# Gathering expert rows with one fp32 product, spreading gates by transposes, and moving one modulation panel

### Which function is being tuned?

```python
for i in range(DEPTH):                       # 4 layers
    mp = _adaln(c_ctx[None, None, :], w_ada[i], b_ada[i])   # shift, scale, gate, twice
    ms = _adaln(c[:, None, :], w_ada[i], b_ada[i])
    ...                                      # mixer of layer i
    xp = xp + mp[2] * yp                     # gated residual add
    xs = xs + ms[2] * ys
    hp = _modulate(_rmsnorm(xp, norm2[i]), mp[3], mp[4])
    hs = _modulate(_rmsnorm(xs, norm2[i]), ms[3], ms[4])
    xp = xp + mp[5] * _moe(hp, *moe_args)
    xs = xs + ms[5] * _moe(hs, *moe_args)

def _moe(h, ...):                            # top-1 group, top-2 experts in it
    ...
    hg = jnp.einsum('td,edf->tef', t, w_gate)
    hu = jnp.einsum('td,edf->tef', t, w_up)
    act = jax.nn.silu(hg) * hu * gates[:, :, None]
    y = jnp.einsum('tef,efd->td', act, w_down)
```

### What does the change do?

The tokens are kept once, in float32 (`htok`), with `P` in float32; the gather is one float32 product for each tile and half instead of two fp32r products. VectorE's six subtractions a layer (`low_part`) and its waits on stored caches and states go away, and the gather waits for ScalarE's copies. The spreading of the gates in layers 0 and 1 uses `PE.transpose` in place of `PE.matmul`. `WOVEN` grows by one: one panel's load and product move from the pooling layer to the end of layer 0's attention.

```diff
-    Pm = keep("P", [2, TILES, SLOTS], R)
+    Pm = keep("P", [2, TILES, SLOTS])
...
-    (hlo, hhi), _ = region(("h_lo", [TILES, D], R), ("h_hi", [TILES, D], R), start=mix0)
+    (_, htok), _ = region(("unused3", [TILES, D]), ("h_tokens", [TILES, D]), start=mix0)
...
-    WOVEN = STATIC_ADA - 5
+    WOVEN = STATIC_ADA - 4
...
         for q in range(4):
-            last = PE.matmul(ps[bank][:, q * 128:(q + 1) * 128],
-                             mods[:, v * KD + 4 * half + q, c:c + 1].broadcast_to([128, 128]), ident,
-                             start=True, stop=True)
+            last = PE.transpose(ps[bank][:, q * 128:(q + 1) * 128],
+                                mods[:, v * KD + 4 * half + q, c:c + 1].broadcast_to([128, 128]), ident)
...
-                if l == 0 and 3 * (i - 3) + t < 5:
+                if l == 0:
                     pe_static_product(pe, 26 + 3 * (i - 3) + t)
...
     def pe_gather(pe, j, half, signal):
         for t in range(TILES):
-            for n, part in enumerate((hhi, hlo)):
-                last = PE.matmul(ps[half][:], Pm[:, j, t, :], part[:, t, half * 512:half * 512 + 512],
-                                 start=t == 0 and n == 0, stop=t == TILES - 1 and n == 1)
+            last = PE.matmul(ps[half][:], Pm[:, j, t, :], htok[:, t, half * 512:half * 512 + 512],
+                             start=t == 0, stop=t == TILES - 1)
...
-            pe.wait_ge(sem("h_lo"), 2 * TILES * l + TILES)
+            pe.wait_ge(sem("h_tokens_sb"), 2 * TILES * l + 2 * TILES - 1)
             pe_row_gather(pe, l, 0, 0)
-            pe.wait_ge(sem("h_lo"), 2 * TILES * (l + 1))
+            pe.wait_ge(sem("h_tokens_sb"), 2 * TILES * (l + 1))
             pe_row_gather(pe, l, 0, 1)
...
-            if l % 3 == 0:
-                dve.wait_ge(sem("cache_stored"), 32 * (l // 3 + 1))
-            elif l % 3 == 2:
-                atleast(dve, "state_stored", 16 * RH)
-            for t in range(2):
-                low_part(l, 0, t)
...
-        def low_part(l, half, t):
-            o = slice(half * 512, half * 512 + 512)
-            dve.wait_ge(sem("h_hi"), 2 * (TILES * l + t) + half + 1)
-            V.tensor_tensor(hlo[:, t, o], ps[2 * t + half][:], hhi[:, t, o].bitcast(F), ALU.subtract).then_inc(sem("h_lo"), 1)
...
-            low_part(l, 0, 2)
-            for t in range(TILES):
-                low_part(l, 1, t)
...
-                S.activation(hhi[:, t, half * 512:half * 512 + 512], ps[m][:], ACT.Copy).then_inc(sem("h_hi"), 1)
+                S.activation(htok[:, t, half * 512:half * 512 + 512], ps[m][:], ACT.Copy).then_inc(sem("h_tokens_sb"), 1)
```

More of the change, by code:

```diff
@@ L102, in build_trunk @@
     from concourse import mybir
-    F, R, I32 = mybir.dt.float32, mybir.dt.float32r, mybir.dt.int32
+    F, I32 = mybir.dt.float32, mybir.dt.int32
     ALU, ACT, AX = mybir.AluOpType, mybir.ActivationFunctionType, mybir.AxisListType
@@ L1650, in weigh @@
             split = lambda a: a.rearrange("p t (u c) -> p t u c", u=4)
-            V.tensor_tensor(split(weighted[:]), split(Pm[:, j].bitcast(F)), share_u[:, :, u].unsqueeze(3).broadcast_to([128, TILES, 4, SUB]), ALU.mult)\
+            V.tensor_tensor(split(weighted[:]), split(Pm[:, j]), share_u[:, :, u].unsqueeze(3).broadcast_to([128, TILES, 4, SUB]), ALU.mult)\
                 .then_inc(sem(signal), 1)
```

### What did one profiled run look like?

The page is one execution under the profiler, slowest core; times in us unless marked ns, Lnnn a source line. Parts: engine busy times, 40 slices in busy tenths (PEclk is TensorE's granted clock), DMA queues, the critical chain, the costliest instruction groups (busy, mean ns, idle before and its releaser), DMA issues. The chain is left out here.

```text
span 1574.2 us, 18279 instructions
## 1 busy us (share of the span) xinstructions
PE 1450.7 (92%) x6721; PEld 763.9 (49%) x6721; DVE 761.2 (48%) x1846; ACT 308.7 (20%) x680; POOL 85.0 (5%) x97
## 2 busy tenths in 40 slices
PE   5999898999888999899999999999998998989975
PEld 2335445444355443456666666454443446454432
DVE  0244303644565643576666666026545455156434
ACT  1104302111124111231111111022111125031101
POOL 0000001000110000100000000010001010100001
PEclk9999999999998999999999999999999999999997
DMA  9999977799895998935555554546998730059995
GB/s 362 331 338 325 387 285 287 290 422 422 331 364 208 396 424 365 318 120 180 179 175 173 173 173 160 197 199 249 421 423 345 294 114 0 1 228 399 423 422 198
DMA packets 152278, 436.87 MB, mean 278 GB/s; under 512 B 6944, under 2 KB 63104, under 8 KB 123136
## 3 DMA queue, kind: packets, MB, share of 16 engines
q1 hardware_dynamic: 136816, 396.93, 66.1%
q10 hardware_dynamic: 11920, 26.24, 4.4%
q0 software_dynamic: 3456, 12.58, 2.3%
HBM read 414.20 MB, written 21.53 MB: 277 GB/s over the span
## 5 line engine op out<-in xcount | busy, mean ns | idle before, releaser
L975 PE MATMUL bank<-gate_up_weights,hT_gathered 128*64 128x512 f32 (+1 forms) x1280 | 256.4, 602 | 16.1 <-SPq L535 15.2
L975 PEld LDWEIGHTS bank<-gate_up_weights,hT_gathered 128*64 128x64 f32 (+1 forms) x1280 | 83.1, 133 | 181.8 <-issue 181.6
L813 PE MATMUL bank<-panel,hT 128*128 128x512 f32 x384 | 166.4, 592 | 1.7 <-ACT hT L1903 1.7
L989 PE MATMUL bank<-down_weights,actT 128*64 128x512 f32 (+1 forms) x640 | 138.5, 603 | 2.2 <-ACT actT L2105 2.2
L643 PE MATMUL bank<-panel,hT 128*128 128x512 f32 x288 | 129.8, 609 | 4.7 <-ACT hT L1903 2.4
L1397 DVE SCALAR_TENSOR_TENSOR ada_sums<-panel,cond_columns,ada_sums 128x384 f32<-128x384 f32 x224 | 121.2, 611 | 0.0
L813 PEld LDWEIGHTS bank<-panel,hT 128*128 128x128 f32 x384 | 72.8, 190 | 89.9 <-issue 89.4
L960 PE MATMUL bank<-h_hi,P 128*128 128x512 f32 x216 | 95.9, 444 | 3.1 <-DVE h_lo L1586 3.1
L643 PEld LDWEIGHTS bank<-panel,hT 128*128 128x128 f32 x288 | 55.0, 194 | 77.7 <-issue 77.7
L960 PE MATMUL bank<-h_lo,P 128*128 128x512 f32 x216 | 88.9, 412 | 0.0
L643 PE MATMUL bank<-panel,oT 128*128 128x512 f32 x192 | 84.3, 595 | 1.3 <-ACT oT L2014 1.3
(11 more groups left out here) (327 smaller groups left out, 1909.9 us busy)
## 6 DMA issues: line engine op xcount, KB each, us to landing
gate_up_weights<-in_gate_up_halves SPq DMA_DIRECT2D x148, 1024.0 KB, 13.7
down_weights<-in_down_rows SPq DMA_DIRECT2D x74, 1024.0 KB, 13.7
panel<-in_w_ada SPq DMA_DIRECT2D x27, 2048.0 KB
panel<-in_w_ada SPq DMA_DIRECT2D x16, 1536.0 KB
ada_panel_third<-in_w_ada SPq DMA_DIRECT2D x9, 2048.0 KB
y_by_slot<-y_rows ACTq DMA_DIRECT2D x32, 512.0 KB, 8.2
panel<-in_ret_w_in SPq DMA_DIRECT2D x16, 1024.0 KB
panel<-in_attn_w_qkv SPq DMA_DIRECT2D x6, 2048.0 KB
```

The lines of the kernel that those rows point to most:

```text
L813: last = PE.matmul(ps[t][:], hT[:, k, t * 128:(t + 1) * 128], panel[f % 2][:, k, :], start=k == 0, stop=k == KD - 1)
L975: last = PE.matmul(ps[2][width * s:width * s + width, :], hg[:, j, k, width * s:width * s + width], gu_ring[w][:, 2 * k // KD, :, k % (KD ...
L989: last = PE.matmul(ps[6 + half][width * s:width * s + width, :], actT[:, c, width * s:width * s + width], dn_ring[w][:, c, half * 512:half ...
```

### What were the times without the change?

| | |
|---|---|
| median of 3 runs | 1576.84 us (1572.36 to 1578.01) |
| the profiled execution's own time | 1576.01 us |
| its span | 1574.2 us |
| PE busy | 1450.7 us (92%) |
| PEld busy | 763.9 us (49%) |
| DVE busy | 761.2 us (48%) |
| ACT busy | 308.7 us (20%) |
| mean DMA rate | 278 GB/s |

### What happened to the run time?

Change in run time: +3.5%.

The changed kernel takes 1630.03 us (median, 1625.71 to 1633.08), against 1575.78 us for the kernel before in the same runs: 1.0346 times as long, with a 95% interval of 1.0324 to 1.0368. That is +54 us. The profiled execution took 1632.69 us, its span is 1630.9 us (before: 1574.2 us).

The account below looks back on a forecast made before the run. The prediction took TensorE, not the weights, to bound the expert rows. Its terms, +67 (woven gathers) + 6 (first gathers) - 2 (queue slack) - 7 (gates and panel) = +64 us, gave 1641 us, range 1624 to 1652.

Parts of the forecast that it names:

- That TensorE paces the rows: Expert rows: TensorE, idle 0.9 us in all before 1024 gate and up products, never for weights, sets the pace.
- +2.40 us a row for the longer gather: Expert rows: each half gather grows by 1.20 us, a row by 2.40; seven woven gathers a layer give +67 us.
- 15.2 / 4 = 3.8 us: Ahead of each layer's ninth row: a 3.8 us wait for the units' weights, absorbing the ninth row's 2.4 us gather.
- the credit for the wait: Ninth row of each layer: its gather's 2.4 us counted as absorbed by the wait for the units' weights.
- 67 - 2 = 65: All expert rows: +67 us for seven woven gathers a layer, and -2 us as the DMA queue gains slack.
- +6 us for the first gather of each layer: First gather of a layer: starts about 0.6 us earlier but runs partly at the low clock, +1.5 us a layer.
- -7 us for the gates by transposes and the moved panel: Gates over 64 columns: -6 us, of which ScalarE's copies may keep 2; pooling layer: near 2 us and one load less.
- the 2 us of slack: Expert rows: part of the remaining growth perhaps absorbed as the DMA queue gains slack, 0 to -5 us, taken as -2.

### Why was the prediction right, and where its terms were off?

**The main cause.** The kernel got slower because the gather of an expert row takes longer as float32 products than as split fp32r ones. Half a gather was six fp32r products of 0.232 us, 1.39 us; it became three float32 products of 0.86 us, 2.6 us. A layer has eight full rows of two experts and a ninth for what did not fit, and each full row holds the gather of the next. The gather stands on TensorE between products that leave no gap, so a row grew from 14.83 to 17.19 us, 2.36 us, eight times a layer. With the gather's change alone the kernel took 1639.06 us; with the two other parts alone 1574.15 us, against 1576.91 for the kernel before in those runs. With one fp32r product in place of the float32 one, the low part of the tokens left out, a row took 13.70 us. The Trainium skill, in "FP8 and Floating Point Precision" under "TensorE Precision Notes", says that true FP32 takes four passes through the array; the rows agree roughly, since 0.86 us is 3.7 times the 0.232 us of an fp32r product with as many columns. If the fp32r product is one pass, which the ratio suggests and no run tests otherwise, the split in two parts cost two passes and the plain product four. In measured times, two fp32r products took 0.46 us and the one float32 product that replaced them 0.86 us: halving the count of products was no saving.

**That TensorE paces the rows: right.** The forecast took this from the lack of idle time before the gate and up products. Rows of 13.70, 14.83 and 17.19 us followed the length of the gather alone. But the margin was not what the forecast thought. The forecast took the rows to have weights to spare, but the transfers were slower than the rows: a row needs 6.8 MB, 16.1 us at the 424 GB/s seen, so any row under 16 us runs on the lead that the transfers had. The Trainium skill, in "DMA: Bandwidth & Descriptors" under "Where 436 GB/s comes from", gives 435 GB/s as the ceiling of the ports; the 421 to 425 GB/s of these stretches lie just below it.

**+2.40 us a row for the longer gather: right in size** (2.36 measured).

**"15.2 / 4 = 3.8 us" for the wait before the ninth row: wrong, the main step that failed.** The ninth row works on units of 32 tokens that did not fit. The forecast spread the wait for the units' weights over four layers, and let it absorb the ninth row's gather in each. It was one wait of 15.2 us, in layer 3, the only layer whose ninth row loads four units' weights and not two. In layers 0 to 2 nothing absorbed anything: all eight gathers counted, 18.5 us a layer where 16.8 were forecast before the credit for the wait. In layer 3 the slower rows let the transfers keep up, the wait shrank to 2.5 us, and of 18.5 us only 5.8 were left. The wait follows the pace: 25.3 us with rows of 13.70, 15.2 with 14.83, 2.5 with 17.19. The rows gave +61.5 us in all against the forecast's 67 - 2 = 65.

**+6 us for the first gather of each layer: wrong in sign, small.** The four stretches from the rank products to the first row changed by -1.0, -0.8, -0.8 and +1.3 us. VectorE's subtractions no longer stand ahead of the gather or of the exponential that ScalarE's table load waits behind. In layer 1 the gather began 3.18 us after the rank products before and 2.46 after, and TensorE's wait for the gathered rows behind it was 1.02 us before, for ScalarE's copy right behind the table load, and 0.40 us after. The clock had its share. In layers 1 and 2 the stretch ran at a granted clock of 1.00, where it had been 0.83 and 0.84 before, and all of the first gather took 5.42 us. In layer 3 part of it ran at the lower level (granted clock 0.74 for the stretch) and it took 7.49 us; only there was the loss that the forecast expected of all. That layers 1 and 2 stayed at the upper level was in part luck: in the profiled execution with the gather's change alone the stretch of layer 1 ran at 0.72 and took 12.17 us, 2.9 us longer than the same stretch at 1.00 in the changed kernel.

**-7 us for the gates by transposes and the moved panel: right direction, too large.** With both parts alone the kernel gained 2.8 us. The transposes give 5.7 us, uncertain by some 4: 16 columns go from 3.84 to 1.96 us, which is 7.5 us over the 64 columns. The forecast's mistake is the panel, which it took for a product and a load less in the pooling layer. The pooling layer did get shorter, but in layer 0 the panel's product became the last of its column stack (the panels whose products ScalarE takes out of one bank with one copy), behind the last projection. With the panel moved alone, ScalarE's copy of that stack went from 249.72 to 261.98 us and held the squares of the next norm behind it; from the start of that projection to the expert layer's rank products it took 27.37 us, against 20.47 before. That kernel took 1579.87 us, 3.0 us more than before.

**The total.** Forecast 1641 us, measured 1630.03, inside the range of 1624 to 1652. The forecast's sum of +64 us becomes, with the measured terms, 64 - 3.5 (rows, 61.5 for 65) - 7.3 (first gathers, -1.3 for +6) + 4.2 (gates and panel, -2.8 for -7) = +57 us, against 56.7 between the profiled spans and 54 between the medians. The 3.5 us of the rows hide larger errors that nearly cancel. Layer 3 gave back 12.7 us, for which the forecast had 2.4 (its ninth row's gather) and at most the 2 us of slack. Against that the ninth rows' gathers of layers 0 to 2, 7.2 us, were left out of the sum, and they lengthened the kernel in full. That the term for the rows came so close was luck; the length of a row was not.

**What stays open.** The gather's ratio times that of the other two parts is 1.0399 x 0.9979 = 1.0377, a little above the 1.0346 measured together, but the three intervals are each about 0.002 wide to either side, so no interaction is shown. The profiled execution with the gather alone was 11.5 us longer than that of the changed kernel. Of this, 2.9 us are the 12.17 us of layer 1, at the lower clock, and 4.0 us lie after the ninth row of layer 3, where TensorE stood 4.2 us with nothing that the profile shows to wait for; why the clock was lower and what that pause was is not known. Of the transposes' 5.7 us, the stretch from the ninth row of layer 0 to the rank products of layer 1 shows 1.6 (83.15 us with the panel moved alone, 81.58 with the transposes too); where the rest comes from was not resolved, as the start of layer 0's last projection lay anywhere from 251.4 to 254.4 us in the profiled executions.

### What carries over to other kernels?

Count passes of the array, not instructions: time one product of each type in the trace before trading a split pair for one wide one. Before a wait is divided among the stages, look at how often it occurs and where. And when a product moves to the end of a group, ask what copy waits for the whole group and what stands behind that copy in its engine's queue.

### What did the runs show of the hardware that was not expected?

A transfer queue can be over its rate for a whole layer without a wait for it: with rows of 13.70 us, which ask for 6.8 MB where 423 GB/s bring 5.8, TensorE shows no wait for weights in the eight full rows of layer 3 (its longest pause there was 0.84 us, for VectorE), and then one of 25.3 us. A transpose of 128 columns, at 1.96 / 16 = 0.12 us, took half the time of the float32 product of the same shape (3.84 / 16 = 0.24 us), at the full clock in both, and is one record against two.
